# PEER channel mixer on one core: two dense units and three gathered rows per score step, one row per gate block

**Profiler page.** The page is one execution under the profiler, slowest core; times in us unless marked ns, Lnnn a source line. Parts: engine busy times, 40 slices in busy tenths (PEclk is TensorE's granted clock), DMA queues, the critical chain, the costliest instruction groups (busy, mean ns, idle before and its releaser), DMA issues. The chain is left out here.

```text
span 4230.1 us, 49863 instructions
## 1 busy us (share of the span) xinstructions
PE 3700.6 (87%) x17208; PEld 2783.0 (66%) x17208; DVE 2486.9 (59%) x5436; ACT 991.9 (23%) x2782; POOL 1506.8 (36%) x1332
## 2 busy tenths in 40 slices
PE   9788957677899989889999689958999899899996
PEld 4477844445777767777777445536777677677775
DVE  0155542332598898874555513354897988745556
ACT  0132201122122255430000112211222455410000
POOL 0021213332033566565555200000344656654542
PEclk9898977888999989989999899978999899899998
DMA  3100057786488999999999575414698999999996
GB/s 133 44 14 18 28 162 192 212 227 191 164 315 296 354 398 417 416 396 372 392 400 406 218 264 178 151 52 146 262 343 317 401 416 416 408 380 383 388 406 236
DMA packets 366292, 1154.18 MB, mean 273 GB/s; under 512 B 33602, under 2 KB 157140, under 8 KB 338075
## 3 DMA queue, kind: packets, MB, share of 16 engines
q0 software_dynamic: 159920, 570.80, 35.3%
q1 hardware_dynamic: 180330, 511.00, 33.0%
q10 hardware_dynamic: 25792, 69.21, 4.3%
HBM read 1084.85 MB, written 61.52 MB: 271 GB/s over the span
## 5 line engine op out<-in xcount | busy, mean ns | idle before, releaser
L2079 POOL DMA_INDIRECT peer_ru<-in_u_rows,peer_expert x512 | 777.0, 1518 | 1644.2 <-DVE peer_dot L2395 812.4
L2162 PE MATMUL peer_bank<-peer_xT,peer_u 128*128 128x288 f32 x4096 | 1036.7, 411 | 0.0
L2162 PEld LDWEIGHTS peer_bank<-peer_xT,peer_u 128*128 128x128 f32 x4096 | 778.8, 193 | 207.7 <-issue 0.8
L2395 DVE CUSTOM_DVE_ANT_0 peer_ru<-peer_ru,x 128x1024 f32<-128x1024 f32 x512 | 625.3, 1222 | 468.5 <-PE peer_bank L2217 426.5
L2385 DVE SCALAR_TENSOR_TENSOR y<-peer_rv,peer_weight,y 128x1024 f32<-128x1024 f32 x512 | 657.7, 1285 | 88.5 <-issue 50.3
L2087 POOL DMA_INDIRECT peer_rv<-in_v_rows,peer_expert x512 | 518.8, 1013 | 223.8 <-issue 146.0
L2217 PE MATMUL peer_bank<-peer_u 128*128 128x288 f32 x1408 | 354.3, 414 | 27.5 <-DMA peer_u<-in_v 27.5
L2239 ACT ACTIVATE peer_act_g<-peer_dot 128x1 f32<-128x1 f32 x512 | 103.3, 202 | 1150.9 <-DVE peer_dot L2395 1142.6
L2217 PE MATMUL peer_bank<-region 128*128 128x288 f32 x1408 | 345.0, 406 | 0.0
L2217 PEld LDWEIGHTS peer_bank<-peer_u 128*128 128x128 f32 x1408 | 271.8, 194 | 108.2 <-DMA peer_u<-in_v 32.5
L2217 PEld LDWEIGHTS peer_bank<-region 128*128 128x128 f32 x1408 | 267.5, 190 | 73.9
(11 more groups left out here) (528 smaller groups left out, 4744.6 us busy)
## 6 DMA issues: line engine op xcount, KB each, us to landing
peer_u<-in_uT SPq DMA_DIRECT2D x128, 1024.0 KB, 8.6
peer_u<-in_v SPq DMA_DIRECT2D x32, 2048.0 KB, 13.0
region<-in_v SPq DMA_DIRECT2D x32, 2048.0 KB, 12.2
mlstm_w_in<-in_w_in_o SPq DMA_DIRECT2D x30, 1792.0 KB, 7.3
mla_vals<-in_cache_ckv POOLq DMA_DIRECT2D x256, 128.0 KB, 5.7
peer_held<-in_wq SPq DMA_DIRECT2D x16, 2048.0 KB, 8.8
mla_keys<-in_keysT SPq DMA_DIRECT2D x176, 144.0 KB, 5.2
scratch_early<-peer_hidden ACTq DMA_DIRECT2D x44, 576.0 KB, 9.7
```

The costliest lines, as they stand in the source:

```text
L2079: pool.indirect_dma_start(ru[:, n % U_ROWS, :], None, u_rows, bass.IndirectOffsetOnAxis(ap=expert[:, T, k:k + 1], axis=0)).then_inc(ru_in[ ...
L2162: mm = mmul(bank[:, UNIT_BANKS[i], 0:TD], u[:, h % URING, i % 2, k, :], xT[:, k, :], start=k == 0, stop=k == KD - 1)
L2395: V.tensor_tensor_reduce(r, r, x[:, T, :], 1.0, 0.0, ALU.mult, ALU.add, dot[:, n:n + 1]).then_inc(dot_ok, 1)
```

**Starting point.**

- median time: 4237.89 us
- profiled execution, its time / its span: 4231.82 / 4230.1 us
- busy over the span: TensorE, VectorE, ScalarE, GpSimd: 87%, 59%, 23%, 36%
- DMA, mean over the span: 273 GB/s
- score steps, second layer: 3014 to 3136 us
- twelve units after them: 3136 to 3183 us
- final stages: 3183 to 3330 us
- gate blocks: 3330 to 3676 us
- sums: 3676 to 4195 us

**Task.**

```python
def blk(xb):                                   # 128 tokens
    q = (xb @ wq).reshape(PEER_BLOCK, PEER_HEADS, PEER_QDIM)
    s1 = einsum('bhd,nd->bhn', q[..., :half], k1)
    s2 = einsum('bhd,nd->bhn', q[..., half:], k2)
    t1, i1 = top_k(s1, 16)
    t2, i2 = top_k(s2, 16)
    cand = t1[..., :, None] + t2[..., None, :]
    top, sel = top_k(cand, 16)                 # 128 experts per token in all
    idx = take_along_axis(i1 * 128 + i2, sel)
    gate = softmax(top)
    act = gelu(einsum('bd,bhkd->bhk', xb, u_tab[idx])) * gate
    return einsum('bhk,bhkd->bd', act, v_tab[idx])
```

**Modification.** Each of the 14 score steps that has a unit gets a second one, after the score product; so 38 units instead of 24 come before the final stages. Each score step takes three rows instead of two, each gate block one instead of one or (every fourth) two; the rows among the sums go from 100 to 102. A row is added to y three picks after its dot product instead of two.

```diff
-LAG = 2
+LAG = 3
...
-FIRST = 24
+FIRST = 38
...
 def gathers_after():
-    at = {("rank", c): 2 for c in range(2 * PH)}
+    at = {("rank", c): 3 for c in range(2 * PH)}
     at |= {("final", n): FINAL_ROWS[n] for n in range(len(DTS))}
-    at |= {("mark", b): 1 + (b % 4 == 3) for b in range(MARKS)}
+    at |= {("mark", b): 1 for b in range(MARKS)}
...
 def dense_queries():
...
     for i, c in enumerate(range(n + 2, 2 * n)):
-        items += [("q", c), ("unit", 10 + i), ("s", c)]
+        items += [("q", c), ("unit", 10 + 2 * i), ("s", c), ("unit", 11 + 2 * i)]
     return items
```

**Estimate beforehand.** The prediction took TensorE to pace the score steps, and TensorE or VectorE the gate blocks with or without a unit. Per layer 54 - 22 + 2 = 34 us, 68 us for two, gave about 4304 us, range 4262 to 4334.

**Outcome.** The kernel now needs 0.75% more time.

The kernel after takes 4275.44 us (median of 4 runs, 4264.47 to 4283.81) against 4238.73 us before, so the medians differ by 37 us. The ratio on record is 1.0075 with a 95% interval of 1.0055 to 1.0095, which is 32 us, from 23 to 40; it is not the quotient of the two medians. The profiled execution took 4264.47 us, its span is 4262.1 us.

The account below looks back on a forecast made before the run.

Parts of the forecast that it names:

- Fourteen units lengthen the score steps by 54 us per layer: Score steps: TensorE sets the pace, a unit costs 3.88 us, so 14 more lengthen the stage by 54 us.
- The extra row costs nothing beside the second unit: Score steps: one more row gives VectorE 2.5 us per step, under the step's added 3.9 us; TensorE stays pacer.
- The gate blocks with a unit become TensorE's at some 4.9 us, 48 times: Gate blocks with a unit: DMA needs 4.6 us, TensorE 4.7 us; taken as 4.9 us, 48 times, 235 us.
- Eighteen blocks without a unit go at VectorE's 3.8 us: Gate blocks without a unit: VectorE's 3.6 us, 3.8 us with gather latency, 18 times, 68 us.
- That makes 324 us instead of 346: 22 us saved.: Whole gate-block stage, per layer: forecast at 324 us after against 346 us before, saving 22 us.
- TensorE's slow restart: Gate blocks: a term of some 5 us in the forecast 324 us per layer.
- the last six blocks: End of the gate blocks: a term of some 16 us in the forecast 324 us per layer.
- 34 us per layer: Net forecast slowdown of each layer's mixer: 54 - 22 + 2 = 34 us.
- Two more rows among the sums cost 2 us: Sums: two more rows there were forecast to add 2 us per layer.
- The other side: Gate blocks: DMA alone limits, giving back 67 us; 11 us less per layer, about 4216 us; chance of faster 0.07.

**Why the direction was right and the size was not.**

The main cause of the slowdown: 14 units per layer were moved to a place where TensorE was already the pacer, and so cost their full 3.88 us each; the gate blocks that they came from did not get that time back (with the units moved alone, 14 of 54 us per layer). The score steps with the twelve units behind them went from 169.4 to 223.7 us per layer, and the gate blocks only from about 358 to 316 us. Over two layers that is +108.6 - 84.6 = +24 us, against +37 us measured, and +25 us when the same kernel was timed once more. With the second unit per step alone the kernel took 80 us more than before; with the rows' move alone (three rows per step, one per block, the units as before) 11 us more.

- *Fourteen units lengthen the score steps by 54 us per layer.* Right, to 0.3 us in both layers. TensorE was busy for every microsecond of these steps before and still is; each of the 14 units was paid at its full 3.88 us.
- *The extra row costs nothing beside the second unit.* Right: the steps took 223.8 us with the rows and without them, and DMA rose to 384 GB/s where some 395 was forecast. Alone it is not free: with three rows and one unit the stage took 203 us instead of 169, with VectorE now the slower engine.
- *The gate blocks with a unit become TensorE's at some 4.9 us, 48 times.* Right in kind, 4.77 us each, with TensorE busy for 230 of 230 us. Before, with DMA at 412 GB/s and the chain going over the landing of v rows, such a block took 5.1 us; now DMA is at 384 GB/s.
- *Eighteen blocks without a unit go at VectorE's 3.8 us.* Right in number, 3.75 us and 68 us for the 18, and in part by luck. VectorE was busy for 67.25 of 68 us, so no gather latency was left to add to its work. The latency made up for the late window of the next point: that window holds 304 us of VectorE's work, the whole stage 315 us, and with 315 the same sum gives (315 - 225)/72 + 2.5 = 3.75 us by itself.
- *"That makes 324 us instead of 346: 22 us saved."* This is the step that failed. The saving is 41.4 us in the second layer and 43.2 in the first. The 346 us were read from a window that began 11 us late: it started at 3330 us, and the first gate block stands at 3318.65 us, so the stage took 357.6 us. The 324 were 8 us too many: 4.9 instead of 4.77 us for 48 blocks is 6 us, and the 5 us for TensorE's slow restart, which no row of the prediction supports, were 1.5 us (6.28 us from the last block at the lower clock to the next, instead of 4.77); against that the last six blocks took nearly 18 us instead of 16. The cost was sized from instruction to instruction and the saving from a window against a sum of parts; only the second had an error of this size, and it is why 34 us per layer were forecast where the two stages show 12. (The sum as written also gives 4306 us and not 4304.)
- *Two more rows among the sums cost 2 us.* Not shown: from their first to their last product the sums took 4.0 us more in one layer and 1.3 us less in the other.
- *The other side: the blocks stay limited by DMA alone and give back 67 us.* Not with this list of units, but the price was sound: with the units spread evenly over the blocks, the stage ran at 410 GB/s throughout and gave back 70 and 67 us in the two layers, and the kernel took 4214 us, 29 us less than before. So the change lost by the rule that spreads units, which gives none to a block while fewer units than blocks remain. It put 18 blocks limited by VectorE in front of 48 limited by TensorE, where the same work mixed was limited by neither of the two and ran into DMA instead, its chain going mostly over the landing of v rows. What the even spread would do to the kernel before, where only 4 blocks went without a unit, was not run. The Trainium skill, "DMA: Bandwidth & Descriptors", section "Where 436 GB/s comes from", gives 435 GB/s as the ceiling of the 16 ports by which the DMA engines reach SBUF; the plateaus of 410 to 417 GB/s seen here stay below it. The some 358 GB/s that the same section of the Trainium skill says bind transfers between HBM and SBUF did not hold for this one core, which kept 412 GB/s for 346 us before the change.

What stays open is why the medians differed by 37 us in the first timing and by 25 in the second. The intervals of the two ratios overlap (23 to 40 and 16 to 33 us), and parts that no edit touches differ between launches by as much: the first layer's first query product, before which all these kernels do the same work, began at 1145 us in the trace of the full change with a lag of two and at 1159 us in that with the units spread.

**What to carry to other kernels.**

Work moved between stages is priced on the engine that paces each of them: it is paid in full where that engine takes it in, and where it leaves, it gives back what it took of the engine that paces that stage, here of DMA, until another engine becomes the pacer. The units' move alone cost 54 us per layer and gave back 14. When a list is thinned, look at how the rule that fills it spreads what is left; integer division that gives nothing at first makes two stretches with different limits, and here these took 316 us where the mixture took 291. Measure a stage from its first to its last instruction, on both sides of the sum.

**What was not expected.**

The mixture is better than it looked. A block with a unit needs 4.77 us of TensorE, one without 3.75 us of VectorE; evenly mixed, the average block took 291/72 = 4.0 us, with TensorE, VectorE and DMA all above 90%. One row less in every fourth block was enough to hand the limit from DMA (5.1 us for a block with a unit) to TensorE (4.77 us, busy for 296 of 296 us with the rows' move alone). And adding a row to y two picks after its dot product instead of three made no difference (4265 against 4269 us), although VectorE's waits for ScalarE's weights in the first layer's steps and final stages rose from 13.7 to 23.9 us: the steps took 223.8 us with either, so these waits fit into time that VectorE had to spare.
